# Parts of one unit made earlier, a last round without parts, a residual by DMA, and lifts wholly in high and low parts

## The chip, the cores and the metric

One Trainium2 chip with its 8 cores. All run the same program; each computes 64 of the 512 tokens, and nothing is exchanged. The metric is device time in microseconds of the slowest core. The kernel before takes 395.76 us (median of 3 runs, 394.89 to 395.87).

## The reference

A decoder layer on 512 tokens of width 1024 in float32: an RMSNorm and one input projection into four causal mixers (mLSTM, short convolution, Mamba-2, stick-breaking attention) and four sets of gates; each mixer's 512 columns are lifted to 1024, gated and summed, projected, and added to x. Then a gated MLP, a second residual and a last RMSNorm.

```
lifted = jnp.einsum('bsie,ied->bsid', ycat, w_lift[l])
g = jax.nn.sigmoid(gates.reshape(Bn, S, N_BRANCH, D_MODEL))
merged = jnp.einsum('bsid,bsid->bsd', g, lifted)
x = x + merged @ w_out[l]
x = x + conv_glu_mlp(rmsnorm(x, ffn_norm_g[l]), w_up[l], ffn_conv_w[l], ffn_conv_b[l], w_down[l])
return rmsnorm(x, final_norm_g)
```

`conv_glu_mlp` is an up projection to 2 x 2816 columns, a causal convolution of width 3, `silu(g) * u`, and a down projection.

## The kernel before, in words

**Units and parts.** All large weights come as one stream of 170 units of 128x1024 float32 (512 KB), in the order `ORDER`, issued by SP (L499) into a ring of raw slots. A unit of the list `WHOLE` is used raw: TensorE multiplies in float32 (`whole_rows`, L536). Every other unit (list `SPLITS`) is split: ScalarE writes its high part in fp32r (`hi_until`, L903), VectorE the low part, raw less high (`lo_until`, L1230), and TensorE multiplies high by high, high by low and low by high, each in one pass (`rows_of`, L547; for the 128-column windows, `window`, L574). The parts lie in a ring of 5 (`PARTS`), so the high part of a unit waits until the unit five places before it in `SPLITS` has been used. A raw slot comes free when the low part is made, or, for a whole unit, when TensorE has used it. The planner `ring_slots` gives each unit the slot that is expected to come free first; `lead` says how many parts may be made ahead. How far each engine makes parts at each point of its program is written out by hand as calls of `hi_until` and `lo_until`.

**Stages.** 15 slots `s`: in each, a batch of four units (gates, or rows that are turned) for the core's own 66 tokens, and in the first ones a window unit for all 512 tokens. Window s writes bank P0 or P1 in turn, and VectorE takes it out scaled by the roots of all tokens (`conv_scaled`, L1289). The roots come from the squares of the keys: ScalarE squares them and takes the root (L935 to L955), VectorE writes them on a diagonal (`r_diag`, L1282), TensorE turns that into a row (`key_roots`, L556), VectorE copies the row (`r_win`, L1308). Then the weighted sums of the attention (`weighted_x`, L594), taken out of their banks by ScalarE (`z_put`, L978), and the values (L604).

**Lifts.** Eight lifts, two halves of each of four branches, in the order `LIFTS`. Each has two units: the first split (the branch's tiles 0 and 1 in `y_hi`, `y_lo`), the second whole (tiles 2 and 3). They write banks P0 and P1 in turn. VectorE multiplies each by its gate (L1525, L1531) and from the third on adds it to `merged` (L1533). Lifts 0 and 1 go before the second half of the values, 2 to 7 behind it. `merged` is turned (L799) and multiplied by w_out; in the units of w_out every second is whole.

**FFN.** 11 rounds t, each with four up units (three split, one whole), and, three rounds later, two down units (L858) into banks M2 and M3. A down unit is split, and h too: `h_parts` holds 64 columns high and 64 low, so the 128 rows of the banks are the sums of the high and of the low part. In round 3 two float32 matmuls (L866) add x1, the residual, into rows 0 to 63. Between up and down stand, for each round, ScalarE's scaled copy (L1155), TensorE's transposes (L799), ScalarE's own taps (L1164), VectorE's taps (L1235), silu (L1169), product (`hidden`, L1587), and the high and low parts of h (L1173, L1591).

**End.** ScalarE copies rows 64 to 127 (L1204), VectorE adds them to rows 0 to 63 (L1626), ScalarE squares (L1207), VectorE adds the two halves' sums (L1628), ScalarE makes the root, VectorE scales (L1633), SP stores.

POOL issues a few small transfers: x_own_tok, and the last norm's gains (L513), once both halves of x1 are made.

## Time and profile before

| | |
|---|---|
| median of the runs | 395.76 us |
| profiled execution | 397.44 us |
| its span, slowest core (3) | 395.7 us |
| spans of the cores | 389.3 to 395.7 us |
| TensorE matmul busy | 361.2 us (91%), 1711 matmuls |
| VectorE busy | 265.1 us (67%) |
| ScalarE busy | 250.6 us (63%) |
| weight and input bytes | 95.44 MB, 241 GB/s |

The span is from the first to the last instruction of the slowest core. A matmul's row holds its duration, which overlaps that of the next; the distance of two starts is the pitch. Idle time in brackets is that of the engine just before the row, and the arrow names what ended it. PE is the matmul side of TensorE, DVE VectorE, ACT ScalarE, SPq SyncE's queue.

### The profile page before, as it was taken

The page shows a single profiled execution, that of the slowest core. Times are in us where ns is not written, and L with a number is a line of the kernel's source. Part 1 is how long each engine was busy: PE and PEld are TensorE (multiplying, and loading weights), DVE is VectorE, ACT ScalarE, POOL GpSimd, SP SyncE. Part 2 cuts the span into 40 slices and gives each one's busy share as a digit, 9 for nine tenths or more (in the row PEclk, how much of TensorE's full clock was granted, in tenths as well). Part 3 has the DMA queues.
Part 4 walks back from the last instruction along what each step waited for, and adds up shares of the span by engine and source line. Part 5 has one row for each costly group of instructions (what it writes and reads, how often), then busy time and mean ns, then how long its engine had stood idle before and what let it go on. Part 6 is the DMA issues. An engine that isn't in the chain of part 4 may idle for free. (4 is left out here: it accounts for less than half of the span.)

```text
span 395.7 us, 4785 instructions; the slowest of 8 cores (389.3 to 395.7 us)
## 1 busy us (share of the span) xinstructions
PE 361.2 (91%) x1711; PEld 242.4 (61%) x1711; DVE 265.1 (67%) x423; ACT 250.6 (63%) x374; POOL 2.5 (1%) x8
## 2 busy tenths in 40 slices
PE   0899399999989999999999989999999999999952
PEld 0656177766767777677787877744445456565641
DVE  1674598879789656288266330457456999999872
ACT  2667856977896345736576474132359998998852
POOL 1000000000000000000000000000000000000000
PEclk9999779999999999999999999999999999999996
DMA  7999559657537586148993795999779999999601
GB/s 182 299 330 321 206 156 307 190 193 247 169 107 272 205 267 213 55 143 234 297 345 151 207 292 222 291 316 383 283 242 278 327 325 344 327 309 335 249 2 27
DMA packets 26487, 95.44 MB, mean 241 GB/s; under 512 B 3006, under 2 KB 3150, under 8 KB 26464
## 3 DMA queue, kind: packets, MB, share of 16 engines
q1 hardware_dynamic: 26080, 94.39, 73.2%
q0 software_dynamic: 240, 0.61, 0.7%
q8 instruction: 14, 0.23, 0.2%
q10 hardware_dynamic: 144, 0.14, 0.1%
q14 instruction: 9, 0.07, 0.1%
HBM read 94.86 MB, written 0.26 MB: 240 GB/s over the span
## 5 line engine op out<-in xcount | busy, mean ns | idle before, releaser
L1230 DVE TENSOR_TENSOR w_lo<-raw,w_hi 128x1024 fp32r<-128x1024 f32 x83 | 99.1, 1220 | 33.9 <-ACT w_hi L903 33.7
L903 ACT ACTIVATE w_hi<-raw 128x1024 fp32r<-128x1024 f32 x83 | 86.0, 1053 | 35.2 <-PE ps_P L574 15.3
L574 PE MATMUL ps_P<-xn_hi,w_hi 128*128 128x512 f32 x96 | 40.8, 425 | 16.0 <-DVE xn_lo L1258 11.7
L547 PE MATMUL ps_O<-w_hi,xo_hi 128*66 128x512 f32 (+1 forms) x120 | 47.6, 396 | 1.5 <-DVE w_lo L1230 1.5
L547 PE MATMUL ps_O<-w_lo,xo_hi 128*66 128x512 f32 (+1 forms) x120 | 47.2, 393 | 0.0
L547 PE MATMUL ps_O<-w_hi,xo_lo 128*66 128x512 f32 (+1 forms) x120 | 47.1, 392 | 0.0
L574 PE MATMUL ps_P<-xn_hi,w_lo 128*128 128x512 f32 x96 | 39.6, 413 | 0.0
L574 PE MATMUL ps_P<-xn_lo,w_hi 128*128 128x512 f32 x96 | 39.3, 409 | 0.0
L574 PEld LDWEIGHTS ps_P<-xn_hi,w_hi 128*128 128x128 f32 x96 | 19.3, 201 | 21.7 <-issue 17.5
L1230 DVE TENSOR_TENSOR w_lo<-raw_more,w_hi 128x1024 fp32r<-128x1024 f32 x21 | 25.3, 1219 | 6.1 <-ACT w_hi L903 6.0
L547 PE MATMUL ps_P<-w_hi,x_hi 128*66 128x512 f32 x66 | 27.7, 420 | 0.4 <-issue 0.3
L547 PE MATMUL ps_P<-w_lo,x_hi 128*66 128x512 f32 x66 | 26.0, 394 | 0.0
L547 PE MATMUL ps_P<-w_hi,x_lo 128*66 128x512 f32 x66 | 25.9, 393 | 0.0
L547 PEld LDWEIGHTS ps_O<-w_hi,xo_hi 128*66 128x66 f32 (+1 forms) x120 | 16.4, 137 | 12.2 <-DVE w_lo L1230 2.0
L877 ACT ACT_TABLE_LOAD x17 | 21.8, 1283 | 2.9 <-DVE d_w L1481 1.4
L547 PEld LDWEIGHTS ps_O<-w_lo,xo_hi 128*66 128x66 f32 (+1 forms) x120 | 16.4, 137 | 11.2
L547 PEld LDWEIGHTS ps_O<-w_hi,xo_lo 128*66 128x66 f32 (+1 forms) x120 | 16.4, 137 | 10.6
L903 ACT ACTIVATE w_hi<-raw_more 128x1024 fp32r<-128x1024 f32 x21 | 21.8, 1053 | 1.3 <-PE ps_O L547 1.3
L574 PEld LDWEIGHTS ps_P<-xn_lo,w_hi 128*128 128x128 f32 x96 | 19.3, 201 | 4.4
L574 PEld LDWEIGHTS ps_P<-xn_hi,w_lo 128*128 128x128 f32 x96 | 19.3, 201 | 3.8
L1235 DVE SCALAR_TENSOR_TENSOR f_cv<-ps_O,vec,f_cv 128x64 f32<-128x64 f32 x88 | 18.9, 277 | 1.4 <-ACT f_cv L1164 1.0
L858 PE MATMUL ps_M<-down_hi,h_parts 128*128 128x512 f32 x36 | 17.6, 488 | 0.0
(281 smaller groups left out, 600.5 us busy)
## 6 DMA issues: line engine op xcount, KB each, us to landing
raw<-w_stream SPq DMA_DIRECT2D x93, 512.0 KB, 5.9
raw_more<-w_stream SPq DMA_DIRECT2D x50, 512.0 KB, 10.7
raw_late<-w_stream SPq DMA_DIRECT2D x19, 512.0 KB, 9.1
xw<-x_win SPq DMA_DIRECT2D x4, 512.0 KB, 11.0
raw_early<-w_stream SPq DMA_DIRECT2D x4, 512.0 KB, 18.7
keys<-x_keys SPq DMA_DIRECT2D x4, 512.0 KB, 20.1
raw_spare<-w_stream SPq DMA_DIRECT2D x4, 512.0 KB, 12.5
cst<-consts SPq DMA_DIRECT2D x1, 497.5 KB, 16.2
```

The lines of the kernel that those rows point to most:

```text
L547: ins = pe.matmul(ps[0:x.shape[-1], :], x[:, k0 + k, :], w[:, c], start=(first and k == 0 and q == 0), stop=(last and k == 1 and q == 2))
L574: ins = pe.matmul(ps[:, :], w[:, c], x[:, k, :], start=(k == 0 and q == 0), stop=(k == KD - 1 and q == 2))
L858: ins = pe.matmul(ps[:, :], h_parts[:, f, :], w[:, e * T:e * T + T], start=(f == 0 and q == 0), stop=(f == NFF - 1 and q == 1), skip_group ...
L877: act.preload_act_table_set(name)
L903: act.activation(parts_of(u)[0], place, ACT.Copy).then_inc(S["hi_made"], 1)
L1230: dve.tensor_tensor(parts_of(u)[1], raw_of(u)[0], parts_of(u)[0].bitcast(F32), ALU.subtract)\
L1235: return dve.scalar_tensor_tensor(out=out, in0=x, scalar=w, in1=out, op0=ALU.mult, op1=ALU.add)
```

## The change

- `WHOLE` loses the second units of the lifts and gains the two down units of the last round (20 and 21). `y_hi` and `y_lo` hold all four tiles of each branch; both units of a lift go through `rows_of`.
- The last round of down is multiplied raw, in float32, by h itself, into rows 0 to 63 alone. The high and low parts of its h are not made.
- The residual is no longer a matmul. Behind final_bc, POOL issues a transfer of x1 from SBUF to rows 64 to 127 of SBUF (`x1_res`), and VectorE adds it to rows 64 to 127 of the banks before the last round; this replaces ScalarE's copy.
- The parts of the third window unit (split unit 11) are made right behind the roots: `hi_until(11)` and `lo_until(11)` ahead of the slots.
- `xo_raw` goes; own x is loaded, squared and scaled in one tile, so VectorE's scaling waits for ScalarE's square. dq, zs and rs_c lie lower in the map, and the transfers into that place wait for `yc_made` instead of `c_y_made`.

```
-WHOLE = [u for u in ORDER if u[0] in ("lift", "out") and u[-1] % 2 or u[0] == "up" and u[-1] == 3 or u[0] == "value"]
+WHOLE = [u for u in ORDER if u[0] == "out" and u[-1] % 2 or u[0] == "up" and u[-1] == 3 or u[0] == "down" and u[1] >= NFF - 2 or u[0] == "value"]
 SPLITS = [u for u in ORDER if u not in WHOLE]
...
                     x_part(q)
-                sp.dma_start(xo_raw[:], x_own).then_inc(S["xo_loaded"], 16)
+                sp.dma_start(xo[:], x_own).then_inc(S["xo_loaded"], 16)
             if u == ("win", 1):
...
                 sp.wait_ge(S["split_used"], USED[ORDER[LAST_BATCH]])
-                sp.wait_ge(S["c_y_made"], 1)
+                sp.wait_ge(S["yc_made"], 4)
             elif RING <= RING_SLOT[n] < RING + EXTRA:
...
+        pool.dma_start(x1_res[OUT:P, :], x1[HALO:OWN, :]).then_inc(S["res_loaded"], 16)
+
     @block.tensor
...
             pe.wait_ge(*(read("d_out") if i == 3 else (S["y_split"], Y_NTH[i] + 1)))
-            rows_of(ps, ("lift", n, 0), y_hi[:, i], y_lo[:, i], 0, True, False)
-            whole_rows(ps, ("lift", n, 1), (ya[:, 2:4], yb[:, 2:4], yc[:, 2:4], yd)[i], False, True)
+            for q in range(2):
+                rows_of(ps, ("lift", n, q), y_hi[:, i], y_lo[:, i], 2 * q, q == 0, q == 1)
...
                         turn_up(t - 1)
+            if t - DOWN_LAG == UPS - 1:
+                break
             if t >= DOWN_LAG:
...
                         ins = pe.matmul(ps[:, :], h_parts[:, f, :], w[:, e * T:e * T + T], start=(f == 0 and q == 0),
-                                        stop=(f == NFF - 1 and q == 1), skip_group_check=True)
+                                        stop=False, skip_group_check=True)
                 ins.then_inc(S["split_used"], 1)
                 if t == UPS - 1 and f % 2 == 0:
                     turn_up(t)
-            if t == DOWN_LAG:
-
-                for e in range(2):
-                    pe.matmul(ps_of(f"down{e}")[0:OUT, :], cst[0:OWN, K_IDENT + HALO:K_IDENT + OWN], x1[:, e * T:e * T + T],
-                              start=False, stop=False, skip_group_check=True)
+
+
+        pe.wait_ge(S["h_made"], UPS)
+        pair = [arrived(u) for u in down_units(UPS - 1)]
+        for e in range(2):
+            for n, w in enumerate(pair):
+                ins = pe.matmul(ps_of(f"down{e}")[0:OUT, :], h[:, (UPS - 1) % 2, n, :], w[:, e * T:e * T + T], start=False,
+                                stop=(n == 1), skip_group_check=True)
+            ins.then_inc(S["down_done"], 1)
...
         act.wait_ge(S["xo_loaded"], 16)
-        act.activation(sq_o[:], xo_raw[:], ACT.Square).then_inc(S["n0_sq"], 1)
+        act.activation(sq_o[:], xo[:], ACT.Square).then_inc(S["n0_sq"], 1)
         act.wait_ge(S["ws_loaded"], 16)
...
         act.activation(r_key[:, 1, :], r_key[:, 1, :], ACT.Exp, scale=-0.5).then_inc(S["n1_rstd"], 1)
+        hi_until(11)
...
                     act.wait_ge(*(None, read(f"turned{B_BB}"), (S["yc_made"], 4))[branch])
-                    act.activation(y_hi[:, branch], (ya, yb, yc)[branch][:, 0:2], ACT.Copy).then_inc(S["y_hi_made"], 1)
+                    act.activation(y_hi[:, branch], (ya, yb, yc)[branch][:], ACT.Copy).then_inc(S["y_hi_made"], 1)
             if s == 2:
...
                 act.wait_ge(S["ya_made"], 1)
-                act.activation(y_hi[:, 0], ya[:, 0:2], ACT.Copy).then_inc(S["y_hi_made"], 1)
+                act.activation(y_hi[:, 0], ya[:], ACT.Copy).then_inc(S["y_hi_made"], 1)
...
                 act.wait_ge(S["split_used"], USED[("value", 7)])
-                act.activation(y_hi[:, 3], tiles_of(PLACE["d_out"][0], 2, OWN), ACT.Copy).then_inc(S["y_hi_made"], 1)
-                act.activation(yd[:], ps_of("d_out")[:, 2 * OWN:4 * OWN].rearrange("p (n w) -> p n w", w=OWN), ACT.Copy)\
-                    .then_inc(S["y_hi_made"], 1)
+                act.activation(y_hi[:, 3], tiles_of(PLACE["d_out"][0], 4, OWN), ACT.Copy).then_inc(S["y_hi_made"], 1)
             if n == 7:
...
         hidden_high(UPS - 2)
-        hi_until(SPLIT_BY[("down", NFF - 2)])
         own_taps(UPS - 1)
-        hi_until(len(SPLITS))
         silu(UPS - 1)
-        hidden_high(UPS - 1)
         table(EXP_LN)
-        for e in range(2):
-            act.wait_ge(S["split_used"], len(USED))
-            act.activation(x2_lo[:, e * T:e * T + T], ps_of(f"down{e}")[OUT:P, :], ACT.Copy).then_inc(S["x2_lo_made"], 1)
         for e in range(2):
...
             x_low(k)
-        dve.wait_ge(S["xo_loaded"], 16)
-        dve.tensor_tensor(xo[:], xo_raw[:], vec[:, V_MIX:V_MIX + KD].unsqueeze(2).to_broadcast([P, KD, REACH]), ALU.mult)\
+        dve.wait_ge(S["n0_sq"], 1)
+        dve.tensor_tensor(xo[:], xo[:], vec[:, V_MIX:V_MIX + KD].unsqueeze(2).to_broadcast([P, KD, REACH]), ALU.mult)\
             .then_inc(S["xo_ready"], 1)
...
         ins.then_inc(S["n1_diag"], 1)
+        lo_until(11)
...
                     dve.wait_ge(S["y_hi_made"], n + 1)
-                    dve.tensor_tensor(y_lo[:, branch], (ya, yb, yc)[branch][:, 0:2], y_hi[:, branch].bitcast(F32), ALU.subtract)\
+                    dve.tensor_tensor(y_lo[:, branch], (ya, yb, yc)[branch][:], y_hi[:, branch].bitcast(F32), ALU.subtract)\
                         .then_inc(S["y_split"], 1)
...
         dve.wait_ge(S["y_hi_made"], 3)
-        dve.tensor_tensor(y_lo[:, 0], ya[:, 0:2], y_hi[:, 0].bitcast(F32), ALU.subtract).then_inc(S["y_split"], 1)
+        dve.tensor_tensor(y_lo[:, 0], ya[:], y_hi[:, 0].bitcast(F32), ALU.subtract).then_inc(S["y_split"], 1)
...
             if n == 3:
-                dve.wait_ge(S["y_hi_made"], 5)
-                dve.tensor_tensor(y_lo[:, 3], tiles_of(PLACE["d_out"][0], 2, OWN), y_hi[:, 3].bitcast(F32), ALU.subtract)\
+                dve.wait_ge(S["y_hi_made"], 4)
+                dve.tensor_tensor(y_lo[:, 3], tiles_of(PLACE["d_out"][0], 4, OWN), y_hi[:, 3].bitcast(F32), ALU.subtract)\
                     .then_inc(freed("d_out"), 1)
...
         hidden_low(UPS - 2)
-        lo_until(SPLIT_BY[("down", NFF - 2)])
         taps(UPS - 1)
-        lo_until(len(SPLITS))
         hidden(UPS - 1)
-        hidden_low(UPS - 1)
         dve.wait_ge(S["final_loaded"], 16)
-        dve.wait_ge(S["split_used"], len(USED))
+        dve.wait_ge(S["res_loaded"], 16)
+        dve.wait_ge(S["split_used"], USED[("down", NFF - 3)])
+        for e in range(2):
+            dve.tensor_tensor(x2_lo[:, e * T:e * T + T], x1_res[OUT:P, e * T:e * T + T], ps_of(f"down{e}")[OUT:P, :], ALU.add)\
+                .then_inc(S["x2_lo_made"], 1)
         for e in range(2):
             c = slice(e * T, e * T + T)
             dve.wait_ge(S["x2_lo_made"], e + 1)
+            dve.wait_ge(S["down_done"], e + 1)
             dve.tensor_tensor(x2[:, c], x2_lo[:, c], ps_of(f"down{e}")[0:OUT, :], ALU.add).then_inc(S["x2_made"], 1)
```

## Rows read from the trace of the kernel before

**Rows 1.** Slices of the page: share of the DMA engines, 40 slices of 9.9 us.

```profile
DMA  7999559657537586148993795999779999999601
```

**Rows 2.** Timeline at the roots: start, us, engine, line, tiles, idle before.

```profile
42.17 1.28 ACT L877 ACT_TABLE_LOAD   x1
...
43.20 1.39 PE L556 MATMUL ps_M<-r_diag,cst 128*128 128x512 f32 x2 [3.01 <-DVE r_diag L1282]
...
45.35 1.29 DVE L1289 TENSOR_TENSOR vr<-ps_P,r_win 128x512 f32<-128x512 f32 x2
...
46.56 1.21 DVE L1230 TENSOR_TENSOR w_lo<-raw,w_hi 128x1024 fp32r<-128x1024 f32 x1
...
47.92 0.77 PE L574 MATMUL ps_P<-xn_hi,w_hi 128*128 128x512 f32 x1 [3.33 <-DVE w_lo L1230]
```

**Rows 3.** Tile raw, 22 to 23 us: the transfer of win2, issued at 22.6.

```profile
DMA to landing us min/median/max: 19.0/19.0/19.0
```

**Rows 4.** Windows of core 1, then core 3: PE, PEld, DVE, ACT, POOL, clock, DMA.

```profile
44.00:48.00 4.00, 3.44 (x8) 2.80 (x9) 3.89 (x6) 4.00 (x6) 0.00 (x0) 0.57 0.41 141
...
51.00:54.00 3.00, 3.00 (x8) 2.31 (x7) 2.96 (x4) 0.96 (x2) 0.00 (x0) 0.50 0.00 0
```

**Rows 5.** Timeline ahead of the second weighted sums.

```profile
228.41 1.06 ACT L903 ACTIVATE w_hi<-raw 128x1024 fp32r<-128x1024 f32 x1 [2.60 <-DMA raw<-w_stream]
...
232.37 1.06 ACT L903 ACTIVATE w_hi<-raw 128x1024 fp32r<-128x1024 f32 x1 [0.90 <-DMA raw<-w_stream]
...
233.84 2.49 PE L594 MATMUL ps_P<-d_w,keys 128*128 128x264 f32 x10 [1.04 <-ACT z L978]
```

**Rows 6.** Timeline of the lifts, and the start of the second output half (280.16).

```profile
248.66 2.35 DVE L1230 TENSOR_TENSOR w_lo<-raw,w_hi 128x1024 fp32r<-128x1024 f32 x2
...
257.90 0.43 PE L547 MATMUL ps_P<-w_hi,y_hi 128*66 128x512 f32 x1
...
263.74 0.79 PE L547 MATMUL ps_P<-w_hi,y_hi 128*66 128x512 f32 x1
264.35 0.69 DVE L1531 TENSOR_TENSOR lifted<-ps_P,gate 66x512 f32<-66x512 f32 x1 [0.56 <-PE ps_P L536]
...
265.07 0.69 DVE L1533 TENSOR_TENSOR merged<-merged,lifted 66x512 f32<-66x512 f32 x1
...
265.54 1.88 PE L536 MATMUL ps_P<-raw_more,ya 128*66 128x512 f32 x4
...
266.86 0.79 PE L547 MATMUL ps_P<-w_hi,y_hi 128*66 128x512 f32 x1
...
280.16 0.42 PE L547 MATMUL ps_P<-w_hi,merged_hi 128*66 128x512 f32 x1
```

**Rows 7.** FFN: windows of 316 to 364 us (columns as in rows 4), then timeline.

```profile
316.00:364.00 48.00, 48.00 (x204) 28.13 (x204) 47.24 (x93) 42.58 (x75) 0.00 (x0) 1.00 1.01 327
...
317.77 1.93 PE L866 MATMUL ps_M<-x,cst 66*64 66x512 f32 x4
...
364.69 1.06 ACT L903 ACTIVATE down_hi<-raw 128x1024 fp32r<-128x1024 f32 x1 [0.38 <-DMA raw<-w_stream]
```

**Rows 8.** Timeline of the tail.

```profile
378.35 0.31 ACT L1173 ACTIVATE h_parts<-h 128x128 fp32r<-128x128 f32 x1 [2.54 <-DVE h L1587]
...
379.52 1.28 ACT L1164 ACTIVATE f_cv<-ps_O,vec 128x64 f32<-128x64 f32 x4
...
380.83 1.76 DVE L1235 SCALAR_TENSOR_TENSOR f_cv<-ps_O,vec,f_cv 128x64 f32<-128x64 f32 x8
...
382.51 1.22 DVE L1230 TENSOR_TENSOR w_lo<-raw_late,w_hi 128x1024 fp32r<-128x1024 f32 x1
...
384.65 0.50 PE L858 MATMUL ps_M<-w_hi,h_parts 128*128 128x512 f32 x1 [3.47 <-DVE h_parts L1591]
...
385.64 0.63 PE L858 MATMUL ps_M<-w_lo,h_parts 128*128 128x512 f32 x1
...
390.82 0.15 DVE L1628 TENSOR_TENSOR st<-st 64x1 f32<-64x1 f32 x1 [0.81 <-ACT junk L1207]
```

More of the change, by code:

```diff
@@ L288, in build @@
     OWN_ROOM = m.at
-    xo_raw = m.put("xo_raw", [P, KD, REACH])
     xo = m.put("xo", [P, KD, REACH])
@@ L310, in build @@
     cbm = m.put("cbm", [P, C_GROUPS, SC])
+    dq = m.put("dq", [P, D_HEADS, OWN])
+    zs = m.put("zs", [P, 4, OWN])
+    rs_c = m.put("rs_c", [P, OWN])
     SPARE_ROOM = m.at
-    dq = m.put("dq", [P, D_HEADS, OWN])
     ao = m.put("ao", [P, 4, OWN])
-    zs = m.put("zs", [P, 4, OWN])
     MAX_BC = m.at
@@ L320, in build @@
     ya, yb, yc = (m.put(n, [P, 4, OWN]) for n in ("ya", "yb", "yc"))
-    rs_c = m.put("rs_c", [P, OWN])
     SPLIT_Y = m.at
-    y_hi = m.put("y_hi", [P, 4, 2, OWN], F32R)
-    y_lo = m.put("y_lo", [P, 4, 2, OWN], F32R)
-    yd = m.put("yd", [P, 2, OWN])
+    y_hi = m.put("y_hi", [P, 4, 4, OWN], F32R)
+    y_lo = m.put("y_lo", [P, 4, 4, OWN], F32R)
     m.at = max(m.at, SPLIT_Y + 16 * 4 * OWN, OWN_ROOM + 2 * DOWN_PARTS * 4096)
@@ L389, in build @@
     y_out = nc.alloc_sbuf_tensor_at("y_out", [OUT, D], F32, offset=FEAT + 4096)
+    x1_res = nc.alloc_sbuf_tensor_at("x1_res", [P, D], F32, offset=FEAT)
     final_bc = nc.alloc_sbuf_tensor_at("final_bc", [OUT, D], F32, offset=FEAT)
@@ L418, in build @@
         x1_hi_made up_turned f_tap f_conv f_silu h_made h_hi_made h_split x2_lo_made x2_made n3_sq n3_sum
-        n3_rstd y_made out_stored""".split()
+        n3_rstd res_loaded down_done y_made out_stored""".split()
     S = {n: ctx.enter_context(nc.semaphore(n)) for n in names}
```

## The prediction

> **What bounds the kernel now.** I read the page first, part 1 and the slices: TensorE is busy for 91% of the span, and the DMA line is near full in long stretches, the last from about 300 to 367 us [rows 1]. The chain of waits holds only the last 14 us, so it bounds nothing before the tail; I went on with the waits of TensorE in the timeline. Two are long behind the start: 3.33 us at 47.92 and 3.47 us at 384.65 [rows 2, 8]; between them the one that matters here is of 1.04 us at 233.84 [rows 5]. So TensorE sets the pace from the roots to the FFN, and the question of every part is whether it stands in a TensorE wait, beside TensorE, or in the tail, where VectorE and ScalarE set the end. The FFN is special: VectorE is busy for 47.24 of 48.00 us there, TensorE for all of it, and the DMA share is 1.01; near its end ScalarE waits for the weights themselves [rows 7]. Three resources are full at once, and relief of one alone gives nothing.
>
> All sums are made against the profiled execution (397.44 us around a span of 395.7); the median of the runs shown, 395.76, is 1.68 lower, and I carry the difference over to it.
>
> **A. The third window unit, made in the row of roots.** Now TensorE multiplies the diagonal of roots at 43.20 for 1.39 us and then idles to 47.92, released by the low part of the third window unit, win2 (46.56 to 47.77) [rows 2]. After the edit its high part is ScalarE's next instruction after the roots, at 42.17, ahead of the table load that stands there; 1.06 us puts it at 43.2. VectorE makes the low part behind r_diag, which released the row at 43.20: 43.25 to 44.5, just before the row of roots is there to copy (44.6), so the copy isn't held. What is late next: win2 writes bank P0, which win0 gives back when its scaled copy vr is taken, the first of the two from 45.35, so at 46.0. TensorE starts at 46.05 instead of 47.92: -1.87. Moved past: the gate of batch 0 on ScalarE slips by 1.06 us, and its bank O0 is wanted by batch 2 only after win2; SP's next transfer into the slot goes out 3.3 us sooner, nobody needs it before. The weights of win2, issued at 22.6, took 19.0 us to land [rows 3]: 41.6, 0.5 us ahead of the new start; later than 42.17 would take from the gain what it is later.
>
> **B. The clock in that stretch.** Behind the wait the clock is at 0.50, 1.2 GHz, and in this core it stays there through 51 to 54 us, about 6.1 us from the restart; core 1 shows a mean of 0.57 for 44 to 48, so 86% of 4 us, 3.4, at half and the rest at 2.4 GHz [rows 4]. Half rate costs half the time. If the stretch still ends at 54, 1.87 us more work is done in it: +0.9. If it lasts 3.4 us as in core 1: 2.7 us less, -1.35. The wait is less than half as long, so I lean to the gain: -0.4.
>
> **C. ScalarE's order ahead of the second weighted sums.** ScalarE makes parts up to five ahead in the order of the split units, and today the fifth ahead of the lifts is the first unit of lift 3, which lands at 232.37; the copies z stand behind it, and TensorE waits 1.04 us for them at 233.84 [rows 5]. With every lift unit split, the fifth ahead is the first unit of lift 2, which landed at 228.41. Ahead of it now stands a lift 1 unit, whose part slot is free at 227.4, done 228.5; then table load 1.28, gate 0.69, high part 1.06, first z 0.48: 232.0, before TensorE wants the bank at 232.8. -1.04. (Bounds 0 and -1.04.)
>
> **D. The lifts.** A whole unit costs TensorE four passes, 1.72 us of pitch (1.88 with its drain), and a lift 3.12 in all (263.74 to 266.86) [rows 6]; a split unit is the rest, 1.39. Two split units are 2.78, so 0.34 less for each of eight lifts, -2.7 if nothing else were late. But each also costs ScalarE 1.06 and VectorE 1.14 (two merged take 2.35, the second begins before the first ends). VectorE's load for a lift: product 0.72, sum 0.61, two low parts 2.28, together 3.61, over the 2.78 of TensorE [rows 6]. Lifts 0 and 1 have cover behind them (7 us of values, in which five parts are made), so they give 0.66. From the start of lift 2 (T=0), with five parts ready, TensorE is done with lift 2 at 3.0 (0.2 of drain), VectorE frees it at 3.7, sums, and makes two parts until 6.6; lift 3's product stands at 6.6 to 7.3, its sum and the attention branch's low part (0.45) until 8.4; TensorE wants that low part at 8.34; two parts more, and lift 4's product ends at 11.3, where TensorE wants the bank at 11.2; a low part at 13.2, wanted at 12.7; the sum of lift 5 ends at 15.6, and the transposes of merged, wanted at 14.6, wait for it; two parts, lift 6's product and sum, and merged_low is ready at 19.5, wanted at 18.7; the last sum at 23.1, wanted at 22.6. The second output half starts at 23.4, against 22.26 today (280.16 less 257.90 [rows 6]): +1.1. Then the parts have caught up, since the output units are half whole. D is -0.66 + 1.1, say +0.5. Bounds: -2.7 (VectorE hidden) and +2.3 (the waits three times as long).
>
> **E. The residual.** TensorE loses its 1.93 us [rows 7]. VectorE and the transfers don't move with it, both being full; TensorE just waits longer later, since h of a round comes from VectorE. So 0, bounds 0 and -1.9. The new transfer, 256 KB from SBUF to SBUF on POOL's queue behind final_bc, is half a unit: at the 327 GB/s of rows 7 it is 0.8 us of all engines, issued once x1 stands, while the slices still show 0.7 of the DMA engines busy. Its wait is 85 us later. +0.3 of 0 to 0.8. The square of xo, now ahead of its scaling, lies beside the first window's matmuls: nothing, at most 0.7 (the nearest row of such a width, the product of a lift [rows 6]). SP's wait for yc instead of y costs nothing: the same instruction waits for the last batch, which comes later.
>
> **F. The tail.** Gone: two high parts, two low parts, and both parts of h. ScalarE's own taps start behind the high part of h of the round before, at 378.67 instead of 379.52 and take 1.28; VectorE's taps follow at 379.97 instead of 380.83 and take 1.75; the low part at 382.51 isn't there; h is ready at 382.0 and TensorE starts at 382.04 instead of 384.65 [rows 8]. Raw, the round is eight passes of 64 columns loaded and 512 streamed at 0.43 (the pitch of the whole units at 2.4 GHz): 3.44, over at 385.64. Today it takes as long, 387.98, as most of it runs at the lower clock (0.63 each, pitch 0.43) [rows 8]. Behind it stand today a copy, a sum, a square and its readout, 2.84 us to the sum of squares at 390.82; after the edit the upper rows are added ahead, under the matmuls, and the first half's sum and square lie under the second half's passes: 0.69 + 0.63 + 0.19 and hops, 1.5. So 387.15 instead of 390.82: -3.67. If the cover of the early addition were gone it would cost two sums, 1.4.
>
> Against this speaks the clock. TensorE stands still for 3.47 us today and its matmuls are at one half of the clock from the third on (the 0.63 of 385.64). After the edit it waits about 1.2 us for its transposes, 1.5 before round 10 and 1.0 before the last. No one of them is long; over the stretch of 8 us it is idle for 3.7. I take the full rate. At half rate the eight passes cost 6.9 instead of 3.44: +3.4, a rival.
> The Trainium skill (TensorE: Matmul & The Clock Gate, HAM oscillation) says that a kernel whose bursts of matmuls are parted by waits falls back to the lower clock and begins its next burst cold. By that rule the last round is slow and the tail gains 0.2 us and not 3.67.
>
> Sum: -1.87 - 0.4 - 1.04 + 0.5 + 0.3 - 3.67 = -6.2. Profiled execution 391.2, median 389.6.
>
> **Rivals.**
> 1. The last round runs at 1.2 GHz: 393.0. For: three waits in a row. Against: behind the 1.04 us of 233.84 and the 0.79 us that round 10 waits today, the matmuls kept their pitch of full rate.
> 2. The weight stream swallows what comes before it. From 297 us its slices show 9 and ScalarE waits for landings at 364.69 [rows 1, 7]. If the stream can't start sooner, A to D are lost and E and F stay: 395.8 + 0.3 - 3.7 = 392.4. Against: the two slices from 277 to 297 us show 0.7, and transfers there start when a slot comes free, so the slots, which move with TensorE, set the stream.
> 3. Slower. Place: the lifts. A part slot comes free only when the unit five before is used. If the five are not ready at lift 2, each unit becomes a chain: use, high 1.06, low 1.22, hops 0.1, 2.4 us for each of 12 units, 28.8 instead of 16.7: +12.1 in D's place, 389.6 - 0.5 + 12.1 = 401.2. It decides from 1.9 us per unit. Against: 7 us of values lie ahead, enough for five parts.
> 4. TensorE's savings come through (lifts -2.7, residual -1.9, no +0.3 of the transfer): 389.6 - 3.2 - 1.9 - 0.3 = 384.2. Against: VectorE's 98% in the FFN.
> 5. The early part changes nothing, since weights or bank come late: A and B gone, 391.9.
>
> **Numbers.** Forecast 0.55; rival 1 0.17; 2 0.11; 3 0.05; 4 0.06; 5 0.06. What is told apart from no change in this kernel is 0.3%, 1.2 us. Slower by that: rival 3 and a stack of the upper bounds, 0.06. Within: 0.06. Faster: 0.88. The likeliest case alone spans 387.5 to 391.5 (B from -1.35 to +0.9, D by 1 each way); the range for eight in ten takes in rivals 1, 2 and 5 and part of 4: 386.3 to 393.6.
>
> **What would show it.** A: TensorE's restart after the row of roots released by vr, about 1.5 us behind it. B: the granted clock until 54. C: no wait in the second weighted sums. D: VectorE without idle time in lifts 3 to 7, TensorE waiting for products and merged, and the second output half some 23.4 us behind lift 2. E: a wait ahead of rounds 9 and 10 of down that is longer by 1 to 2 us, and VectorE still at 98%. F: the last round released by h, passes 0.43 apart, first sum beside it. I am wrong if those passes are 0.85 apart, or if VectorE's FFN round grows.

## The result, and the profile after

The changed kernel takes 391.25 us (median of 4 runs, 390.04 to 392.21) beside 395.32 us for the kernel before in the same comparison (4 runs, 394.65 to 395.87): ratio 0.9896, interval 0.9861 to 0.9931. Run again on another chip it gave 0.9890 (0.9865 to 0.9914). The forecast was 389.6 us with a range of 386.3 to 393.6: the time lies inside it, with a gain of 4.1 to 4.4 us instead of 6.2. Executions in which some cores of one die show a clearly lower granted clock than the rest are left out of every time and ratio here. The profiled execution took 391.71 us around a span of 389.1; the forecast had started from a profiled execution of 397.44.

All 8 cores of the changed kernel, each from its first to its last instruction, with its mean granted clock (before: 389.3 to 395.7 us, clock 0.971 to 0.980):

```profile
core 0: 387.0 us, clock 0.991
core 1: 387.3 us, clock 0.985
core 2: 383.7 us, clock 0.990
core 3: 385.3 us, clock 0.998
core 4: 389.1 us, clock 0.988
core 5: 385.7 us, clock 0.992
core 6: 384.8 us, clock 0.992
core 7: 388.2 us, clock 0.981
```

What to see: the clock is higher in every core, and the cores lie 5.4 us apart. The kernel's time is that of the slowest, so a single core says little. I therefore read the moments at which TensorE is through with a weight unit in all 8 cores, in two profiles of each kernel (16 cores each), and took means. These are sums over many rows; "forecast" is my term for the stage. A stage ends when TensorE is through with the unit named. "Down rounds 7 to 9" ends with the twentieth of the 22 down units, which the experiments call the twentieth hidden row.

```
stage (mean us of 16 cores)                     before   after   change   forecast
start to the last unit of batch 1                39.77   39.68    -0.1
to the third window unit (A, B)                  13.92   10.37    -3.55    -2.27
batch 2                                           5.53    6.18    +0.65     none
batches 3 to 14, windows, scores                166.68  167.11    +0.43     none
to the first lift unit (C)                       16.81   16.06    -0.75    -1.04
lifts 0 and 1 (D)                                 4.82    4.17    -0.65    -0.66
values, lifts 2 to 7, first output half (D)      32.44   33.42    +0.98    +1.1
output, up rounds 0 to 3                         32.51   32.51     0
up rounds 4 to 10 (E)                            58.14   56.68    -1.46 \
down rounds 7 to 9 (E)                            6.97    9.48    +2.51 /  +0.3
rest, with the last round (F)                    14.21   10.91    -3.30    -3.67
sum                                             391.80  386.60    -5.20    -6.2
```

**The roots**, core 4 (start us, us, engine, line, what, idle before and its releaser):

```profile
39.85 1.05 ACT L910 ACTIVATE w_hi<-raw 128x1024 fp32r<-128x1024 f32 x1
40.92 1.28 ACT L884 ACT_TABLE_LOAD   x1
...
41.00 1.10 PE L557 MATMUL ps_M<-r_diag,cst 128*128 128x512 f32 x2
43.61 0.50 PE L575 MATMUL ps_P<-xn_hi,w_hi 128*128 128x512 f32 x1 [1.51 <-DVE vr L1290]
...
50.28 0.42 PE L548 MATMUL ps_O<-w_hi,xo_hi 128*66 128x512 f32 x1 [0.94 <-DVE w_lo L1230]
...
40.93 1.22 DVE L1230 TENSOR_TENSOR w_lo<-raw,w_hi 128x1024 fp32r<-128x1024 f32 x1
...
44.44 4.55 DVE L1235 SCALAR_TENSOR_TENSOR xs<-vr,vec,xs 128x511 f32<-128x511 f32 x6 [0.29 <-ACT xs L976]
48.91 3.49 DVE L1230 TENSOR_TENSOR w_lo<-raw,w_hi 128x1024 fp32r<-128x1024 f32 x3
```

The high part stands ahead of the table load, the low part in front of the copy of the row, and TensorE restarts 1.51 us behind the row of roots, released by vr: that is step A as written, against 3.33 [rows 2]. The first row of batch 2 waits 0.94 us for a low part, and the last two VectorE rows say why: six taps of 4.55 us in all stand in front. That wait is new.

**The clock** behind it, windows of core 3 (us, PE, PEld, DVE, ACT, POOL, granted clock, DMA share, GB/s): 1.00 where [rows 4] had 0.57 and 0.50.

```profile
44.00:48.00 4.00, 3.98 (x17) 3.29 (x18) 3.61 (x6) 4.00 (x5) 0.00 (x0) 1.00 0.39 154
```

**The lifts**, core 3 (the counterpart of [rows 6]): TensorE waits 0.24, 0.85 and 0.25 us behind VectorE, and VectorE goes from product to sum to low parts without a pause.

```profile
260.91 0.68 DVE L1532 TENSOR_TENSOR lifted<-ps_P,gate 66x512 f32<-66x512 f32 x1
261.62 0.69 DVE L1534 TENSOR_TENSOR merged<-merged,lifted 66x512 f32<-66x512 f32 x1
262.23 2.35 DVE L1230 TENSOR_TENSOR w_lo<-raw_spare,w_hi 128x1024 fp32r<-128x1024 f32 x2
264.50 0.68 DVE L1532 TENSOR_TENSOR lifted<-ps_P,gate 66x512 f32<-66x512 f32 x1
...
263.50 0.45 PE L548 MATMUL ps_P<-w_hi,y_hi 128*66 128x512 f32 x1 [0.24 <-DVE w_lo L1230]
265.96 0.46 PE L800 MATMUL ps_M<-cst,merged 66*128 66x66 f32 x4 [0.85 <-DVE merged L1534]
...
273.35 0.47 PE L800 MATMUL ps_M<-cst,merged 66*128 66x66 f32 x4 [0.25 <-DVE merged L1534]
```

**The weight stream** behind the lifts and in the FFN, windows of core 4, the slowest:

```profile
270.00:280.00 10.00, 9.12 (x35) 4.15 (x34) 8.17 (x11) 4.68 (x7) 0.00 (x0) 1.00 0.26 105
280.00:300.00 20.00, 19.60 (x80) 9.65 (x79) 12.33 (x22) 12.98 (x27) 1.05 (x2) 1.00 0.99 254
316.00:364.00 48.00, 47.82 (x200) 28.14 (x198) 46.38 (x89) 41.33 (x71) 0.00 (x0) 1.00 1.00 331
```

From 270 to 280 us the DMA engines stand partly idle: 0.26 in this core, 0.40 in core 3, 0.26 to 0.72 over the 8 cores, where the slices of [rows 1] had 0.7 or more. In the FFN VectorE is still busy for 46.4 of 48 us. And at its end (core 4):

```profile
371.48 0.46 PE L800 MATMUL ps_O<-cst,up_tok 66*128 66x66 f32 x4 [2.39 <-ACT up_tok L1161]
...
372.77 0.62 PE L861 MATMUL ps_M<-down_hi,h_parts 128*128 128x512 f32 x1
...
373.18 0.63 PE L861 MATMUL ps_M<-down_lo,h_parts 128*128 128x512 f32 x1
```

TensorE waits 2.39 us, and then its matmuls are 0.41 to 0.43 us apart instead of 0.23: the half clock, which two other cores show there and five don't (the granted clock from 366 to 380 us is 0.88 in cores 4 to 6 and 0.98 or more in the rest).

**The tail**, core 3, beside [rows 8]:

```profile
371.55 0.31 ACT L1179 ACTIVATE h_parts<-h 128x128 fp32r<-128x128 f32 x1 [2.54 <-DVE h L1588]
371.76 1.28 ACT L1170 ACTIVATE f_cv<-ps_O,vec 128x64 f32<-128x64 f32 x4
...
373.07 1.75 DVE L1235 SCALAR_TENSOR_TENSOR f_cv<-ps_O,vec,f_cv 128x64 f32<-128x64 f32 x8 [0.89 <-ACT f_cv L1170]
...
375.24 1.30 DVE L1623 TENSOR_TENSOR x_lo<-x_res,ps_M 64x512 f32<-64x512 f32 x2
...
375.27 1.07 PE L872 MATMUL ps_M<-raw,h 128*64 128x512 f32 x2 [0.90 <-DVE h L1588]
...
376.18 1.02 PE L872 MATMUL ps_M<-raw_late,h 128*64 128x512 f32 x2
...
377.03 1.02 PE L872 MATMUL ps_M<-raw,h 128*64 128x512 f32 x2
...
377.30 0.68 DVE L1629 TENSOR_TENSOR x<-x_lo,ps_M 64x512 f32<-64x512 f32 x1 [0.76 <-PE ps_M L872]
...
380.49 0.15 DVE L1631 TENSOR_TENSOR st<-st 64x1 f32<-64x1 f32 x1 [0.79 <-ACT junk L1207]
```

The last round is released by h, its passes are 0.43 apart (376.18 to 377.03 for two), the first sum lies beside it. From the high part of h to the sum of squares it is 8.94 us, and was 12.47 [rows 8]: 3.53 less.

### The profile page after: what moved, and what is told of

Same layout as the page of the kernel before. It is cut to its first block and busy times, and to the rows that moved or that the text cites. A ratio compares the mean times of both kernels' runs of the same rounds, so it can differ in the third digit from the quotient of the medians.

```text
span 389.1 us, 4827 instructions; the slowest of 8 cores (383.7 to 389.1 us)
## 1 busy us (share of the span) xinstructions
PE 358.5 (92%) x1723; PEld 242.7 (62%) x1723; DVE 273.0 (70%) x430; ACT 255.6 (66%) x376; POOL 3.0 (1%) x9
## 5 line engine op out<-in xcount | busy, mean ns | idle before, releaser
L1230 DVE TENSOR_TENSOR w_lo<-raw,w_hi 128x1024 fp32r<-128x1024 f32 x81 | 96.9, 1220 | 31.6 <-ACT w_hi L910 31.4
L910 ACT ACTIVATE w_hi<-raw 128x1024 fp32r<-128x1024 f32 x81 | 83.5, 1052 | 21.3 <-PE ps_P L575 6.8
L575 PE MATMUL ps_P<-xn_hi,w_hi 128*128 128x512 f32 x96 | 39.9, 415 | 14.5 <-DVE xn_lo L1258 12.0
L1230 DVE TENSOR_TENSOR w_lo<-raw_more,w_hi 128x1024 fp32r<-128x1024 f32 x29 | 35.2, 1216 | 5.0 <-ACT w_hi L910 5.0
L575 PE MATMUL ps_P<-xn_hi,w_lo 128*128 128x512 f32 x96 | 38.5, 401 | 0.0
L575 PE MATMUL ps_P<-xn_lo,w_hi 128*128 128x512 f32 x96 | 38.4, 400 | 0.0
L910 ACT ACTIVATE w_hi<-raw_more 128x1024 fp32r<-128x1024 f32 x29 | 30.4, 1053 | 11.1 <-PE ps_P L548 9.0
L575 PEld LDWEIGHTS ps_P<-xn_hi,w_hi 128*128 128x128 f32 x96 | 18.7, 195 | 19.6 <-issue 13.4
## 6 DMA issues: line engine op xcount, KB each, us to landing
xw<-x_win SPq DMA_DIRECT2D x4, 512.0 KB, 10.6
```

The lines of the kernel that those rows point to most:

```text
L575: ins = pe.matmul(ps[:, :], w[:, c], x[:, k, :], start=(k == 0 and q == 0), stop=(k == KD - 1 and q == 2))
L910: act.activation(parts_of(u)[0], place, ACT.Copy).then_inc(S["hi_made"], 1)
L1230: dve.tensor_tensor(parts_of(u)[1], raw_of(u)[0], parts_of(u)[0].bitcast(F32), ALU.subtract)\
```

## The experiments

Eleven runs, in groups of 4, 4 and 3 that share a chip each. Each kernel is compared with the kernel before on its own chip. "Cores" is the mean span over all 8 cores and the timed runs, less that of the kernel before; the standard error of the difference is 0.1 to 0.3 us. Stage figures are means of 8 cores of one profiled execution of each kernel.

```
kernel                                    ratio (interval)           cores, us
the changed kernel                        0.9890 (0.9865-0.9914)     -5.1
old place of the third unit's parts       0.9928 (0.9907-0.9949)     -2.6
second lift units whole                   0.9873 (0.9854-0.9893)     -5.0
residual by matmul, no transfer           0.9852 (0.9832-0.9871)     -5.2
last down round in parts                  0.9997 (0.9980-1.0014)     -0.8
matmuls and transfer                      0.9871 (0.9850-0.9892)     -5.3
whole lifts, matmul residual              0.9871 (0.9851-0.9891)     -5.5
 .. and two low parts between the taps    0.9835 (0.9811-0.9859)     -5.8
 .. and idle-time matmuls                 0.9855 (0.9836-0.9874)     -6.5
 .. and lifts 0 and 1 in parts            0.9806 (0.9786-0.9826)     -7.5
the kernel before again                   1.0004 (0.9979-1.0030)      0.0
```

**1. The third unit's parts at their old place.**

```diff
-        hi_until(11)        # ScalarE, behind the roots
-        lo_until(11)        # VectorE, behind r_diag
```

> The changed kernel with the parts of the third window unit made at their old place, behind the row of roots (two calls dropped). My theory: the wait of TensorE for the low part of the third window unit comes back (3.3 us instead of 1.5), so the stage from the first batch to the third window unit is 13 to 14 us in the median core instead of 9.65, of which 1.9 us is the wait and the rest the return of the half clock behind it; the 1.1 us that batch 2 lost in the stage behind goes away (5.53 instead of 6.64). Net about +3 us in the median core, 1.0075 of the changed kernel's time, 0.997 of the kernel before. Rival (the half clock is luck, not the length of the wait): the stage grows by 1.9 us only in cores that hold the full clock, and the net is +0.8 us. Second rival (the slowest core decides, and it is one that dropped its clock anyway): cores move by 3 us and the time of the run by less than 1.5.

Measured: 0.9928, 2.5 us of the mean core. The stage to the third unit takes 13.29 us instead of 10.37, batch 2 takes 5.56 in all 8 cores. The net by stages is 2.3 of the 3 us expected. The half clock is back in all 8 cores: windows of core 1,

```profile
45.00:49.00 4.00, 4.00 (x11) 3.13 (x10) 3.90 (x6) 3.33 (x4) 0.00 (x0) 0.50 0.40 131
```

11 matmuls in 4 us at 0.50, where the changed kernel's core 3 had 17 at 1.00. The rival that the half clock is luck, whatever the wait, falls. The second rival holds in part: the run's time moved by 0.4%, 1.5 us, less than the mean core.

**2. The second lift units whole again.**

```diff
+WHOLE = [... u[0] == "lift" and u[-1] % 2 ...]
-            for q in range(2):
-                rows_of(ps, ("lift", n, q), ...)
+            rows_of(ps, ("lift", n, 0), ...)
+            whole_rows(ps, ("lift", n, 1), (ya[:, 2:4], yb[:, 2:4], yc[:, 2:4], yd)[i], False, True)
```

> The changed kernel with the second unit of each lift whole again (four float32 passes). My theory, from the stages of the two traces: the weighted sums lose 1.0 us (the 1.04 us wait is back), lifts 0 and 1 lose 0.65, lifts 2 to 7 and the first output half gain 1.0; +0.65 us at the second output half. The DMA share of 270 to 280 us goes back from 0.26 to about 1.0, so the landings keep their lead up to unit 161 of the stream. First theory on the end: that lead is worth nothing in the median core, so the end is +0.65. Rival: the lead lost in 270 to 280 us is what makes the slowest core wait in the last rounds of down (7.25 us to the eighteenth hidden row instead of 4), so with the lead back the time of the slowest core is 1 to 2 us less than the changed kernel's, in spite of the +0.65.

Measured: 0.9873 beside 0.9890, intervals that overlap; the mean core is the same (-5.0 and -5.1). Neither the 0.65 us of the first theory nor the 1 to 2 us of the rival shows in the times. By stages lifts 0 and 1 lose the 0.65 and the part behind them gains 0.99, as expected, and the stream keeps its lead:

```profile
270.00:280.00 10.00, 10.00 (x39) 4.62 (x38) 4.59 (x6) 4.22 (x9) 0.00 (x0) 1.00 0.86 259
```

(core 3; the changed kernel's core 3 had 0.40.) The 1.04 us wait did not come back as expected: three of 8 cores wait, for 0.3 to 0.6 us. Core 1 shows it, and where it is from:

```profile
225.41 1.06 ACT L915 ACTIVATE w_hi<-raw 128x1024 fp32r<-128x1024 f32 x1 [0.41 <-DMA raw<-w_stream]
226.37 0.83 ACT L991 ACTIVATE z<-ps_P,vec 128x264 f32<-128x264 f32 x2
...
226.89 10.95 PE L597 MATMUL ps_P<-d_w,keys 128*128 128x264 f32 x48 [0.31 <-ACT z L991]
```

The first unit of lift 3 stands ahead of the copy z and has just landed. Over the 16 cores of the kernel before and these 8 the stage is 16.06 or 16.07 wherever that unit lands less than 2.2 us behind the last unit of batch 14, the last batch, and 16.4 to 18.3 where it lands later (2.5 to 4.4). In the changed kernel it lands as late (2.6 to 3.1 in four cores of the first profile) and the stage is 16.06 in all: the order is what removes the wait, how much it removes is up to the landings.

**3. The residual by matmul, no transfer of x1.**

```diff
-        pool.dma_start(x1_res[OUT:P, :], x1[HALO:OWN, :])
+            if t == DOWN_LAG:
+                for e in range(2):
+                    pe.matmul(ps_of(f"down{e}")[0:OUT, :], cst[...K_IDENT...], x1[:, e * T:e * T + T], ...)
-            dve.tensor_tensor(x2_lo[...], x1_res[...], ps_of(f"down{e}")[OUT:P, :], ALU.add)
+            dve.tensor_copy(x2_lo[...], ps_of(f"down{e}")[OUT:P, :])
```

> The changed kernel with the residual added by two float32 matmuls in round 3 again, and no transfer of x1 to the upper partitions. My theory: VectorE sets the FFN, so the 2.0 us that the matmuls cost TensorE up to the last up unit come back as shorter waits in down rounds 9 and 10 (about 4.0 and 2.9 us to the eighteenth and the twentieth hidden row instead of 4.3 and 3.7... 3.2 and 2.9 as before), and the median core ends within 0.4 us of the changed kernel. Rival 1: TensorE's saving was worth its 1.9 us, and the end is 1.9 later. Rival 2: the transfer from SBUF to SBUF costs the weight stream: without it the landings of the late units are 0.5 to 1 us earlier, and the slowest core ends about 1 us sooner.

Measured: 0.9852, against 0.9890, intervals that just touch; the mean core is the same (-5.2 and -5.1). By stages TensorE has its 2 us of work back and loses no time by it: 58.14 us for up rounds 4 to 10, as in the kernel before, and 7.1 for the down rounds behind, together 65.2, where the changed kernel has 66.2. Rival 1 falls: TensorE's two microseconds were worth nothing. Rival 2 is left open here; run 6 takes it up. TensorE's waits in core 4 are now

```profile
373.35 0.50 PE L860 MATMUL ps_M<-w_hi,h_parts 128*128 128x512 f32 x1 [1.06 <-DVE h_parts L1596]
376.37 1.07 PE L876 MATMUL ps_M<-raw,h 128*64 128x512 f32 x2 [0.90 <-DVE h L1592]
```

and no core drops its clock ahead of the last round.

**4. The last down round in high and low parts.**

```diff
-        pe.wait_ge(S["h_made"], UPS)
-        pair = [arrived(u) for u in down_units(UPS - 1)]
-        ...
+        hidden_high(UPS - 1)
+        hidden_low(UPS - 1)
```

> The changed kernel with the last round of down in high and low parts again, h in two parts too; the upper rows stay with the copied residual, added behind the last matmul. My theory: from the twentieth hidden row of down to the end goes back from 11.0 us to between 14.4 and 15 us (raw start 3.45 behind, two sums behind the matmuls), so +3.5 to +4.4 us in every core, ratio to the changed kernel 1.009 to 1.011. Rival: the weights of the last round are landed so late that the parts cost nothing more, since the raw round waits for the same landings: +1.5 us or less.

Measured: 0.9997, 1.011 of the changed kernel's ratio; the mean core is 4.3 us slower. (Round 10 is as the rounds before it, with two high and two low parts and both parts of h.) The stages from the twentieth hidden row take 15.14 us instead of 10.91. The landing rival falls. In core 0 TensorE waits again:

```profile
379.77 0.80 PE L859 MATMUL ps_M<-w_hi,h_parts 128*128 128x512 f32 x1 [3.46 <-DVE h_parts L1585]
```

**5. The changed kernel again.** No edit.

> The changed kernel itself, unaltered, beside the next three on one chip. It settles whether the versions with whole lifts (0.9873 of the kernel before) and with the matmul residual (0.9852) are faster than the change, or were only measured on another chip. Theory 1 (both parts of the change cost the slowest core something): 0.9896 again, 391 us. Rival (another chip): 0.986 to 0.987, 389.5 us, and the parts are worth nothing.

Measured: 0.9890, as theory 1 has it. The differences of 0.2 to 0.4% beside it are at the edge of what intervals of this width tell.

**6. Matmuls and transfer.** As 3, with the transfer kept and its data unused.

> The changed kernel with the residual matmuls of round 3 back and the transfer of x1 kept, its copy unused: beside the version without transfer it prices the transfer, beside the changed kernel the matmuls. Theory 1: the long waits of TensorE in down rounds 9 and 10 are what hurts the changed kernel, since they drop the clock in some cores; here they are short again (3.2 and 2.8 us to the eighteenth and the twentieth hidden row), so this is as fast as the version without transfer, 0.985 of the kernel before. Rival: the transfer hurts the weight stream, and this is as slow as the changed kernel or, with 2 us more of TensorE's work, slower.

Measured: 0.9871, between the two; up rounds 4 to 10 and the down rounds take 65.7 us. By the stages each theory could hold a part: of the 1 us between 65.2 (no transfer) and 66.2 (transfer, no matmuls) half is there. But the changed kernel's own profiles lie 0.9 apart in this figure (65.7 and 66.6), so neither these stages nor the times tell the theories apart.

**7. Whole lifts and matmul residual.**

> Of the change only the third unit's early parts and the raw last round of down: the second units of the lifts are whole, the residual is by matmul, no transfer of x1. From the stages: to the second output half -0.35 us against the changed kernel (53.31 instead of 53.66), 0 to +0.6 in the weighted sums where the lift 3 weights land late, 0 in the FFN. Theory 1 (each part has its own price and they add): 0.983 of the kernel before, 388.3 us. Rival (both undone parts relieve the same wait at the end of the weight stream): no better than the better of the two alone, 0.985.

Measured: 0.9871. The two undone parts don't add. The stages say why. Up rounds 4 to 10 and down rounds together, in us:

```
                      lifts in parts                  lifts whole
residual by transfer  66.2 (16 cores), 66.0, 65.7     65.2
residual by matmul    65.2                            65.3, 65.1, 65.5
```

By these stages only the pair costs, 0.5 to 1.0 us, and either undo takes all or most of it; the kernel before has 65.1. (The second and third figure of the first line are of runs 1 and 4, which have that pair too; the last three of the second line are of runs 7, 8 and 9.) That figures of one combination lie 0.4 apart says how far one profile can be trusted, and the timed runs show less: undoing one half moves the mean core by 0.1 us either way (runs 2 and 3, on another chip than run 5), undoing both by 0.4 (run 7, on the same chip as run 5). So the direction is likely and the size is not settled. The low part of the twentieth hidden row is made 63.0 us behind up round 3 in the mean of the changed kernel's 16 cores, at 62.0 in the kernel before and in run 2, at 62.2 in run 3: with the stream in time it is made at 62, which I read as what VectorE needs, and it is clearly later in the mean where both delays meet. Runs 2 and 3 would then have won the same microsecond each, and run 7 could win it only once.

**8. Two low parts of batch 2 between the taps.**

```diff
             if s == 1:
                 conv_taps(0)
+                lo_until(made[0] + 2)
```

> As the one before, and two low parts of batch 2 are made on VectorE between its taps of the first window unit and those of the second. The wait of about 0.9 us ahead of batch 2 goes (the stage takes 5.56 us instead of 6.65 where it waited), and VectorE's later low parts are just in time. Theory: -0.9 us in the cores that wait there, half of them or more, so -0.5 to -0.9 in the slowest, ratio to the one before 0.998. Rival: the cores that wait there are those that held the clock, thus the fastest ones, and the slowest core, which sets the time, doesn't gain.

Measured: 0.9835 beside 0.9871, intervals that overlap, and 0.35 us in the mean core. Where the clock held, the wait ahead of batch 2 is 0.29 to 0.33 us instead of 0.88 to 0.94, so it shrinks but doesn't go, and the stage takes 6.06 to 6.12 us instead of 6.62 to 6.68. That is two cores; the other six of this profile had the half clock and so no wait to lose (four of 8 in run 7). The fall of the mean of batch 2 from 6.10 to 5.69 us is in part just that, and the stage ahead of it is 0.75 longer in this profile. So the shorter wait is shown, its worth to the kernel is not.

**9. Idle-time matmuls around the row of roots.** Eight matmuls whose result nobody reads, into a bank that is not in use.

```diff
+                for _ in range(3):
+                    pe.matmul(PS["M1"][:, :], xn_hi[:, 0, 0:P], xn_hi[:, 0, :], start=True, stop=True)
                 key_roots()
+                (five more)
```

> The version with whole lifts, matmul residual and two low parts between the taps, and TensorE gets eight idle-time matmuls without use (a bank that nobody has yet): three ahead of the row of roots, five behind it, where it waits for 1.0 and 1.5 us. Theory (the half clock comes from these waits): the clock holds in every core through the third window unit, the stage takes 8.4 to 8.7 us in all cores instead of 8.4 to 13.7 (median 11.1), the mean of the cores falls by 2 us and the slowest by 2 or more, ratio to the kernel before 0.978. Rival (the waits are not the cause, or the clock falls all the same): the stage stays at 11 us and the time at 0.9835, or the matmuls are in the way and it is slower.

Measured: around the row of roots and through the third window unit the clock is 1.00 in all 8 cores, and in the 8 of the next run, where six of 8 fell without the eight matmuls (run 8). Core 4:

```profile
41.00:45.00 4.00, 3.64 (x14) 2.35 (x15) 3.68 (x5) 3.29 (x5) 0.00 (x0) 1.00 0.76 259
45.00:49.00 4.00, 4.00 (x19) 3.31 (x18) 3.93 (x6) 4.00 (x5) 0.00 (x0) 1.00 0.19 52
```

The stage is 8.8 to 10.6 us, mean 9.79 and not 8.4 to 8.7: the wait for the roots ahead of the row (up to 1.6 us here) depends on the key rows' squares, is not touched, and is counted in it. The mean core gains 0.65 us of the 2 expected, batch 2 waits again in every core (6.09), and the run's time (0.9855) doesn't show the gain: in the profile seven cores take 382.9 to 386.0 us and one 387.6, where three down units at the end took 6.8 us instead of 3.2. That filling the waits keeps the clock is shown; what it is worth is not, by this run alone.

**10. Lifts 0 and 1 in parts, 2 to 7 whole.**

> As the one before, with the second units of lifts 0 and 1 in parts (whole in lifts 2 to 7). Theory: lifts 0 and 1 take 4.17 us instead of 4.82 in every core, the weighted sums 16.06 us in every core, as in the changed kernel, since the part in line ahead of the copies z is then of lift 2 and has landed; lifts 2 to 7 and the first output half as with whole units (25.3 us together). -0.65 to -1.0 us, ratio to the one before 0.998. Rival: five parts in line at lift 2 are not there in time, since ScalarE and VectorE made two more before, and lifts 2 to 7 give the 0.65 us back.

Measured: 0.9806, the best of all, 8.0 us under the kernel before on its chip and faster than the changed kernel beyond both intervals. Beside run 9 it is 0.5% in the ratio and 1.0 us in the mean core. The weighted sums take 16.06 and lifts 0 and 1 4.17 us in all 8 cores, the rest of the lifts as with whole units: the rival falls. The cores lie within 2.5 us (382.0 to 384.5) at clocks of 0.991 to 0.998. Where the changed kernel waited 1.51 to 1.77 us, core 0 waits 0.35 and starts at full rate:

```profile
42.15 0.50 PE L581 MATMUL ps_P<-xn_hi,w_hi 128*128 128x512 f32 x1 [0.35 <-DVE vr L1308]
```

**11. The kernel before again.**

> The kernel before, unaltered: a second profile of it, since all terms of my sum came from one execution. Theory 1 (that execution was an unlucky one: its cores' mean span was 392.8 us, against 390.5 and 391.5 us as the mean over all cores of the timed runs): here the median core takes under 13.3 us from the first batch to the third window unit (13.79 there) and the weighted sums take 16.1 to 16.6 us (17.04 there), so the gains of 1.87 + 0.4 and of 1.04 us were read too large by 1 us together. Rival: the same stages again, and the missing 1.1 us went elsewhere in the changed kernel.

Measured: a span of 393.3 us in the slowest core, and a mean of 390.8 over the cores against 392.8 in the first profile. The time is that of the kernel before (1.0004), as it must be for an unaltered kernel. The medians are 13.54 us to the third unit (13.79 in the first) and 16.40 for the weighted sums (17.04). So theory 1 holds for C (0.64 of the 1 us) and for the sum; of A and B it doesn't, as that stage was only 0.25 better and not under 13.3.

## Why the prediction was right or wrong

**The base.** The terms came from core 3 of one execution, 397.44 us, 2.1 above the median of the same comparison (395.32). I subtracted 1.68 for that, but kept the terms, and where that core was unlucky, its terms were too large. C is the case. From core 3 to core 3 the change takes 10.4 us off (395.7 to 385.3), in the mean core 5.2, in the time 4.1 to 4.4. That the total came within 1 us in the mean core is in part luck: A and B gave 1.28 more than forecast, and batch 2 (0.65), the batches behind it (0.43), C (0.29), E (0.75) and F (0.37) took back more than that.

**A** as predicted: 3.33 us of waiting became 1.51 to 1.77 in 16 of 16 cores, released by vr.

**B** was mis-sized, outside its bounds (-1.35 to +0.9). The time at half clock between 40 and 53 us is 6.7 us in the mean core of the kernel before and 2.1 us in the changed one, so at half rate 2.3 us less instead of 0.4; A and B together are -3.55. I had read two cores of one profile, put the drop down to the wait of 3.33 us alone, and took it for something that shrinks. It comes or stays away instead, in 7 of 16 cores of the changed kernel, and the wait that A shortens is not its only cause. TensorE also waits for the roots ahead of the row of roots, which the change leaves as it was (3.01 us in [rows 2], nothing to 2.77 us in the changed kernel), and only 1.1 us of matmul stand between the two waits. In core 1 of the changed kernel the half clock is there before the second wait begins: the two passes of the row take 2.04 us, and 1.10 in the 15 other cores.

```profile
41.10 2.04 PE L557 MATMUL ps_M<-r_diag,cst 128*128 128x512 f32 x2 [2.77 <-DVE r_diag L1282]
44.65 0.79 PE L575 MATMUL ps_P<-xn_hi,w_hi 128*128 128x512 f32 x1 [1.51 <-DVE vr L1290]
45.24 0.63 PE L575 MATMUL ps_P<-xn_hi,w_lo 128*128 128x512 f32 x1
```

The row's 1.39 us in [rows 2] say the same of core 3 before the change. Of the changed kernel's 16 cores the four without a wait ahead of the row kept the clock, the four with the longest (1.53 to 2.77 us) lost it, and of the eight with 0.70 to 1.50 us three did. What decides among those eight is open. Run 9 filled both waits, so it shows that the two together are the cause and doesn't part them.

**The step that was missing** is batch 2: +0.65. I asked what is late next behind the wait that goes, named the bank P0, and stopped one unit too early. Where the clock holds, TensorE reaches batch 2 before VectorE is through with the taps: a wait of 0.88 to 0.94 us in nine of 16 cores, nothing in the seven at half clock. It takes back a fifth of what A and B give together. Run 8 makes the wait smaller (0.29 to 0.33 us) by moving two low parts.

**Batches 3 to 14** are 0.43 longer. Of that 0.20 is in every core, a few hundredths per batch. The rest stands in three cores of the first profile (167.20, 168.46 and 168.86 us instead of 166.9); one of them has the half clock once, from 106.5 us, and its batch 6 takes 16.55 us instead of 15.13. Of all this I know no cause.

**C** had the right mechanism and the wrong size: -0.75. Run 2 shows that it depends on when the first unit of lift 3 lands.

**D** by its own steps: -0.65 and +0.98, against -0.66 and +1.1, VectorE without a pause and TensorE behind products and merged as said. What it left out was the raw slot. A split unit gives it back when its low part is made, a whole one when TensorE is through, and the last parts are late: the DMA engines are partly idle from 270 to 280 us (0.26 to 0.72), and the first weights of up round 4 land 14.9 us ahead of the end of round 3 instead of 19.6.

**E**: that TensorE's 1.93 us are worth nothing was right, and VectorE is the reason given. The price of the transfer (0 to 0.8) was taken by itself. With D's lost lead it is +1.05 in the stages, though the timed runs leave the size open (run 7). My rival 2 had that resource, the weight stream, but swallowing gains from upstream; what it did is add a wait of its own, in some cores with a clock drop behind it (cores 4 to 6 of the first profile).

**F** as predicted: core 3 to core 3 -3.53, mean -3.30, forecast -3.67. Most of the missing 0.37 is the kernel before, whose last round runs partly at full clock in some cores (2.1 to 3.8 us for the same passes, 3.07 in the mean); I had one with 3.33. Rival 1 (half clock in the last round) came in part in 3 of 16 cores: cores 5 and 6 of the first profile and core 4 of the second waited 1.76 us for round 9's parts of h, ran that round at half clock and took 4.2 to 4.4 us for the last one. The other 13 need 3.65, though five of them waited 1.74 to 1.77 us at the same place. What parts the three from the five is open. The Trainium skill (TensorE: Matmul & The Clock Gate, HAM oscillation) says of a kernel whose bursts are shorter than the DMA waits between them that each next burst starts cold. Around the row of roots, where 1.1 us of matmul stand between two waits, the trace bears it out in part (half clock in seven of 16 cores), and run 9 more: with the waits filled there is no half clock. In the tail of core 3 the waits of 0.9 to 1.3 us are shorter than the bursts of 2.1 to 3.3 us between them and the last passes are 0.43 apart: the tail, to which I had applied the rule, is not the page's case. Three other cores dropped their clock there all the same, behind the 1.76 us wait.

Rivals 3, 4 and 5 didn't come: no part chain in the lifts, no gain from fewer passes, and bank and weights were there in time.

## What to carry to other kernels

When a wait goes, follow the engine past the next wait to the one behind: here a fifth of the gain was lost there. Look ahead of it too: the clock drop behind it may be due in part to the wait before. Whoever changes when a buffer is given back changes the stream that fills it, and two such delays that look free one by one can cost together (here up to 1 us in the stages, not settled by the times). Size a term from several cores or executions: the slowest core of one execution is where the terms are largest, and its gains are not what the time shows.

## What was not expected of the hardware

The same wait of 1.51 us is followed by no half clock in core 4, by 3.4 us of it in core 2 and by 6.8 us in core 7, in the same execution; what differs is the wait just before it, ahead of the row of roots (none, 1.06 and 2.12 us). In core 1 the drop had begun with that first wait, of 2.77 us. In the tail a wait of 1.76 us was followed by the half clock in three cores, and the same wait in five others was not. Eight matmuls without use in the two waits around the row took the half clock away there in 16 of 16 cores. And the cores' speeds in one program lie 2.5 to 7 us apart from run to run, from that clock and from the landings: the same transfer, the first unit of lift 3, lands between 0.9 us before and 4.4 us behind the same point of the work.
